# Feed-forward stages: h turned unscaled, the norm's root applied to the gate tiles and in the final addition

**Profile.** How to read it: one execution, slowest core, us unless ns; L and a number is a source line. 1 busy time by engine, 2 the same in 40 slices (tenths; PEclk the granted TensorE clock), 3 DMA queues, 4 the chain that set the end, 5 groups by cost and what they waited for, 6 DMA issues and landing times.

```text
span 2986.9 us, 54746 instructions
## 1 busy us (share of the span) xinstructions
PE 2928.5 (98%) x18452; PEld 2598.6 (87%) x18452; DVE 2124.6 (71%) x3656; ACT 1498.2 (50%) x2410; POOL 680.0 (23%) x443
## 2 busy tenths in 40 slices
PE   8999999999999999999999999999999999999998
PEld 7888888888878888899999988888899999988887
DVE  6667566766766667758986677777758996767776
ACT  4455444444554445445555544455545555554544
POOL 0002100000021002117877400000207877500000
PEclk9998999999999999999999999999999999999999
DMA  6545455555473554457887677776446888777775
GB/s 222 190 161 180 153 167 186 174 183 189 148 233 113 184 187 152 157 173 199 198 211 189 176 247 262 243 240 203 163 163 191 196 209 197 176 235 266 239 244 189
DMA packets 255982, 581.52 MB, mean 195 GB/s; under 512 B 61336, under 2 KB 127168, under 8 KB 255344
## 3 DMA queue, kind: packets, MB, share of 16 engines
q1 hardware_dynamic: 210656, 547.94, 56.8%
q0 software_dynamic: 45200, 31.93, 6.9%
HBM read 542.92 MB, written 36.84 MB: 194 GB/s over the span
## 4 chain that ended last, share of the span: by engine, by line
PE 81%; DVE 10%; ACT 4%; issue 2%; DMA 2%; POOL 1%; SPq 0%; DVEq 0%; ACTq 0%
PE acc L785 31%; PE work L721 26%; PE work L731 9%; PE work L733 5%; DVE wsp L457 4%; PE acc L1205 2%; PE acc L849 2%; ACT wsp L454 2%; DMA ring<-in_stream 2%; PE acc L1342 1%; ACT scratch L1421 1%; PE work L1127 0%; POOL st L584 0%; DVE scratch L2033 0%; PE work L1242 0%
## 5 line engine op out<-in xcount | busy, mean ns | idle before, releaser
L457 DVE TENSOR_TENSOR wsp<-ring,wsp 128x1024 fp32r<-128x1024 f32 x908 | 1105.2, 1225 | 568.7 <-ACT wsp L454 564.4
L454 ACT ACTIVATE wsp<-ring 128x1024 fp32r<-128x1024 f32 x944 | 984.9, 1052 | 506.1 <-PE work L721 251.8
L721 PE MATMUL work<-xsp,wsp 128*128 128x256 f32 x7872 | 971.7, 285 | 6.2 <-DVE wsp L457 3.2
L721 PEld LDWEIGHTS work<-xsp,wsp 128*128 128x128 f32 x7872 | 953.8, 192 | 11.2 <-DVE wsp L457 4.5
L785 PE MATMUL acc<-wsp,hsp 128*128 128x512 f32 x4128 | 955.4, 390 | 6.6 <-DVE hsp L2676 4.7
L785 PEld LDWEIGHTS acc<-wsp,hsp 128*128 128x128 f32 x4128 | 767.8, 188 | 171.1 <-issue 4.4
L731 PE MATMUL work<-xsp,wsp 128*128 128x512 f32 x1408 | 503.7, 400 | 6.5 <-DVE xsp L1861 5.0
L688 POOL DMA_INDIRECT second_dram<-rows_sb,spots x256 | 465.8, 1819 | 148.4 <-issue 90.8
L733 PE MATMUL work<-xsp,wsp 128*128 128x256 f32 x1408 | 395.8, 281 | 0.0
L731 PEld LDWEIGHTS work<-xsp,wsp 128*128 128x128 f32 x1408 | 265.4, 188 | 74.6 <-DVE xsp L1861 6.1
L584 POOL TENSOR_TENSOR st<-st,mhalf 128x1 f32<-128x1 f32 x24 | 20.6, 862 | 1356.4 <-DVE st L1881 805.0
(11 more groups left out here) (355 smaller groups left out, 2138.1 us busy)
## 6 DMA issues: line engine op xcount, KB each, us to landing
ring<-in_stream SPq DMA_DIRECT2D x944, 512.0 KB
back<-second_dram SPq DMA_DIRECT2D x256, 128.0 KB, 3.2
second_dram<-back POOLq DMA_DIRECT2D x32, 512.0 KB, 13.3
second_dram<-arena SPq DMA_DIRECT2D x184, 64.0 KB
rows_sb<-in_rows POOLq DMA_DIRECT2D x10, 512.0 KB, 6.4
second_dram<-acts SPq DMA_DIRECT2D x72, 64.0 KB
second_dram<-rows_sb,spots POOLq DMA_INDIRECT x256
h_saved_dram<-h POOLq DMA_DIRECT2D x2, 1024.0 KB, 5.0
```

What stands on the lines that cost most here:

```text
L454: self.eng.activation(dst[:, 0, :], src, ACT.Copy).then_inc(high_done, 1)
L457: self.eng.tensor_tensor(dst[:, 1, :], src, dst[:, 0, :].bitcast(F32), ALU.subtract)\
L721: mm = pe.matmul(out_, lhsT=w[:, a, 128 * c:128 * c + 128], rhs=xsp[:, b, c, :], start=(c == 0 and n == 0), stop=(c == DC - 1 and n == 2))
```

**Old kernel.**

- runs, us: 2989.1, 2991.7, 2992.09 (median 2991.7)
- profiled execution, us: 2988.89, of which the span of the core is 2986.9
- busy share of the span: PE 98%, PEld 87%, DVE 71%, ACT 50%, POOL 23%
- mean granted TensorE clock: 0.995

**Reference program.**

```
h = h + 0.5 * swiglu(rmsnorm(h, gain))
rmsnorm(x, gain) = x * rsqrt(mean(x * x) + 1e-6) * gain
swiglu(x)        = (silu(x @ w_gate) * (x @ w_up)) @ w_down      # 1024 -> 2816 -> 1024
```

**Change tried.** TensorE turns `h` itself, quarter by quarter as the additions finish (`raw_xT`, `h_quarter`); the fillers go in these stages. The fourth square stands behind the copies of the turned pieces in ScalarE's stream, and the sums and the root come behind `x_lows` in VectorE's. Squares are scaled by 1/16 instead of 1/32 and epsilon by 4, so the root is half of the norm's. After gate and up of tile 0, TensorE spreads the root along the rows of a 128x256 tile (two matmuls of a repeated column with the identity), and ScalarE copies it, times 2, to `root_row`. VectorE multiplies every gate sum by `root_row` before Silu (`gate_scale`). The half root is the factor of the final addition in place of 0.5. The splitting of the fourth weight unit moves ahead of the first Silu. The mixers' own norm keeps the old way.

```diff
+        root_row = xs[:, 1, 0:T]
...
+            def raw_xT(part, before):
+
+                G = Pairs(part, "xT")
+                for q in range(4):
+                    G.claim(pe, q)
+                for b in range(NB):
+                    for c in range(DC):
+                        if c % (DC // 2) == 0:
+                            h_quarter(pe, before, b, c // (DC // 2))
+                        mm = pe.transpose(G.bank(c)[:, 128 * b:128 * b + 128], h[:, b, 128 * c:128 * c + 128], ident)
+                        if b:
+                            mm.then_inc(job_done, 1)
+                return G
...
-            def ffn(part, n, tiles):
-                X = norm_xT(part, xs, ("xs_ready", 4 * n - 3), ("xs_ready", 4 * n - 1), 9 if n > 1 else 0)
+            def ffn(part, n, before, tiles):
+                X = raw_xT(part, before)
...
                 gate_up(0)
+                acc_claim(pe, part)
+                pe.wait_ge(ev("rsqrt_ready"), roots_at[part])
+                for b in range(NB):
+                    mm = pe.matmul(ACC[0][:, 128 * b:128 * b + 128], lhsT=st[:, 2 + b:3 + b].to_broadcast([P, P]), rhs=ident,
+                                   start=True, stop=True)
+                mm.then_inc(ev("roots_spread"), 1)
                 gate_up(1)
-                acc_claim(pe, part)
+                pe.wait_ge(ev("root_row_ready"), n)
                 down(0, True, False)
...
             def ffn(part, l, gain, before, tiles):
-                squares(before)
+                for b, n in ((0, 0), (0, 1), (1, 0)):
+                    square(before, b, n, 1.0 / 16)
...
                 x_highs(part, pr1[:, l, gain:gain + 8])
+                square(before, 1, 1, 1.0 / 16)
...
                 def gate(t, it=0):
-                    G.freed(act, 2 * t, it)
+                    act.wait_ge(ev("gate_scaled"), tiles + t + 1 + 2 * it)
...
-                    split.upto(G.u + (3 * t + 1 if t else 2))
+                    split.upto(G.u + (3 * t + 1 if t else 3))
+                    if t == 0:
+                        act.wait_ge(ev("roots_spread"), tiles // FT + 1)
+                        act.activation(root_row, ACC[0][:, 0:T], ACT.Copy, scale=2.0).then_inc(ev("root_row_ready"), 1)
                     gate(t)
...
             def ffn(part, l, gain, tiles):
-                rms(part, pr1[:, l, gain:gain + 8])
                 G = Group(part, "ffn")
+                split.upto(G.u + 1)
+                if part == "ffn10":
+                    dve.wait_ge(first_in, 32)
+                x_lows(part, pr1[:, l, gain:gain + 8])
+                rms_scale(4.0 * EPS1)
...
+                def gate_scale(t, it=0):
+
+                    G.freed(dve, 2 * t, it)
+                    tt(gsum[:, t % 2, :], gsum[:, t % 2, :], root_row, ALU.mult).then_inc(ev("gate_scaled"), 1)
...
                     gate_sum(t)
+                    if t == 0:
+                        split.upto(G.u + 3)
+                        for b in range(NB):
+                            scaled()
+                        dve.wait_ge(ev("root_row_ready"), tiles // FT + 1)
+                    gate_scale(t)
...
                         gate_sum(t, it)
+                        gate_scale(t, it)
...
                 gate_sum(FT - 1)
+                gate_scale(FT - 1)
...
-                add_to_h(part, (G, 3 * FT - 1), 0.5, 1.0)
+                add_block(0, (G, 3 * FT - 1), st[:, 2:3], 1.0)
+                add_block(1, (G, 3 * FT - 1), st[:, 3:4], 1.0)
+                h_added(dve, part)
```

More of the change, by code:

```diff
@@ L479, in acc_claim, with h_quarter @@
                 pe.wait_ge(acc_free, acc_use[part])
+        def h_quarter(eng, before, b, n):
+            if before is None:
+                eng.wait_ge(x_in[b], 16)
+            elif n == 0:
+                eng.wait_ge(ev("h_half"), NB * acc_use[before] + b + 1)
+            elif b == 0:
+                eng.wait_ge(ev("h_first"), acc_use[before] + 1)
+            else:
+                h_added(eng, before)
         def h_added(eng, part):
@@ L577, in build_program @@
         served = [0]
+        roots_at = {}
         def serve(pool, a, times=1):
@@ L623, in _ @@
                 serve(pool, st[:, 3:4])
+                roots_at[f"ffn1{l}"] = served[0]
                 if l == 0:
@@ L633, in _ @@
                 serve(pool, st[:, 3:4])
+                roots_at[f"ffn2{l}"] = served[0]
             h_added(pool, f"mix1{DEPTH - 1}")
@@ L824, in mix1 @@
             def mix1(part, l):
-                X = norm_xT(part, xs, ("xs_ready", 12 * l + 5), ("xs_ready", 12 * l + 7), 9)
+                X = norm_xT(part, xs, ("xs_ready", 4 * l + 1), ("xs_ready", 4 * l + 3), 9)
                 pe.wait_ge(const_in, 48)
@@ L1363, in _ @@
             for l in range(DEPTH):
-                ffn(f"ffn1{l}", 3 * l + 1, 2 * l * FT)
+                ffn(f"ffn1{l}", 2 * l + 1, f"ffn2{l - 1}" if l else None, 2 * l * FT)
                 mix1(f"mix1{l}", l)
-                ffn(f"ffn2{l}", 3 * l + 3, (2 * l + 1) * FT)
+                ffn(f"ffn2{l}", 2 * l + 2, f"mix1{l}", (2 * l + 1) * FT)
             for l in range(DEPTH):
@@ L1406, in head_squares, with square, squares @@
                     ins.then_inc(ev("head_sums"), 1)
-            def squares(before=None):
+            def square(before, b, n, scale):
+                h_quarter(act, before, b, n)
+                s = slice(512 * n, 512 * n + 512)
+                act.activation(xs[:, b, s], h[:, b, s], ACT.Square, scale=scale,
+                               accum_out=st[:, 8 + 2 * b + n:9 + 2 * b + n]).then_inc(ev("sumsq_half"), 1)
+            def squares(before):
                 for b in range(NB):
                     for n in range(2):
[L1412 to L1422, removed]
+                        square(before, b, n, 1.0 / 32)
             normed = [0]
@@ L1875, in rsqrt, with rms_scale @@
                 dve.wait_ge(ev("rsqrt_ready"), asked[0])
-            def rms_scale():
+            def rms_scale(eps=EPS1):
                 for b in range(NB):
@@ L1880, in rms_scale @@
                     dve.wait_ge(ev("sumsq_half"), 2 * root[0])
-                    ts(st[:, 2 + b:3 + b], st[:, 8 + 2 * b:9 + 2 * b], st[:, 9 + 2 * b:10 + 2 * b], EPS1, ALU.add, ALU.add)\
+                    ts(st[:, 2 + b:3 + b], st[:, 8 + 2 * b:9 + 2 * b], st[:, 9 + 2 * b:10 + 2 * b], eps, ALU.add, ALU.add)\
                         .then_inc(ev("square_ready"), 1)
@@ L1894, in rms @@
                         ts(xs[:, b, s], h[:, b, s], st[:, 2 + b:3 + b], None, ALU.mult).then_inc(ev("xs_ready"), 1)
[L1895 to L1903, removed]
+                l = int(part[-1])
+                dve.wait_ge(const_in, 48)
+                dve.wait_ge(ev("w16_high"), l + 1)
+                tt(w16[:, 1, :], pr1[:, l, P_W16:P_W16 + 128], w16[:, 0, :].bitcast(F32), ALU.subtract)\
+                    .then_inc(ev("w16_low"), 1)
+                split.upto(Group(part, "ttk").u + 1)
                 x_lows(part, gain)
@@ L2293, in mix1 @@
                 split.upto(Group(part, "wout1").u + 4)
-                add_to_h(part, (Group(part, "wout1"), 3), 1.0, 1.0)
+                add_block(0, (Group(part, "wout1"), 3), 1.0, 1.0)
+                add_block(1, (Group(part, "wout1"), 3), 1.0, 1.0)
+                h_added(dve, part)
             normed = [0]
```

4 lines of the change are left out of this document (removed).

**Forecast.** VectorE and ScalarE, waiting only for each other, were taken to bound the tile loop. -7.05 (starts) + 3 x 0.81 (tile 0) + 1.5 (first stage) + 43.7 (multiplication) = +40.6 on 2988.89: forecast 3029 us, range 3016 to 3042.

**Outcome.** New time over old: 1.0106, so slower.

| | before | after |
|---|---|---|
| median of four runs, us | 2990.4 | 3021.6 |
| all runs, us | 2989.1 to 2992.09 | 3020.09 to 3024.61 |
| profiled execution, us (its span) | 2988.89 (2986.9) | 3024.61 (3022.7) |

The changed kernel is slower: ratio 1.0106, 95% interval 1.0094 to 1.0118, or 31 us in the medians. The forecast was 3029 with a range of 3016 to 3042.

What follows compares the result with a forecast made beforehand.

Steps and rivals of the forecast that it cites:

- What bounds the kernel: Feed-forward tile loop: VectorE and ScalarE pace each other at 8.40 us, TensorE's own period 8.39, no slack in either.
- The multiplication: Between gate sum and Silu in every tile: lengthens the VectorE-ScalarE loop by the whole step, 43.7 us over four stages.
- 72 x 0.53: Tiles inside the loop: +0.53 us each, 38.2 in all; lower bound 0.43 (single wait), upper 0.61 (Silu's extra 0.08).
- The start: Start of each stage but the first: transposes right behind the last product gain 2.35 us, three times, -7.05 (bounds 1.9, 2.7).
- Tile 0: First tile of the three later stages: waiting for the spread row costs 0.81 us each (bounds 0.3 and 1.3).
- The first stage: No gain at its start; spread row plus table load falling behind the row's copy cost 1.5 us (bounds 0.3, 2.3).
- The last addition: Final addition of a stage: factor from a column instead of a constant, same instruction, no change.
- Hidden: First rival, tile loop: TensorE paces it, so the multiplication costs nothing; 2984 to 2986 us; chance 0.07.
- The clock at the later starts: Second rival, three later starts: without fillers TensorE falls to half rate, 1.9 us each, 5.7 in all, 3035; chance 0.07.
- inside the tiles: Clock rival in the tile loop: new half-microsecond waits make every tile start cold, some 700 us in all; chance 0.02.
- No shorter start: Third rival, stage starts: ScalarE's copies or VectorE's weight unit replace the root, the 7.05 is lost, 3036 us; chance 0.05.
- What would show it: Trace signs: gate sums 8.9 us apart, TensorE waiting some 0.5 per tile, first gate matmul about 3.3 behind last product.

Runs made afterwards that it cites:

- the two experiments above: One-column Silu early in the first stage: added to the changed kernel, 3023.65 us; added to that kernel with ScalarE's third-weight-unit copy moved ahead of Silu, 2976.17 us.

**Why the prediction came out as it did.**

**What bounds the kernel: right, and shown.** The waits of the earlier trace rows decided between two readings, and three runs confirm the one taken: TensorE's work cut changes nothing, one moved copy without any work cut gives 42 us, and with it the waits for TensorE appear. The Trainium skill ("Perfetto Trace Analysis", Identifying the Most-Contended Engine) takes the engine of highest occupancy for the bottleneck. The measurement differs: by weight loads TensorE leads in both kernels, 110.8 of 130 us before and 112.7 of 140 after, VectorE has 86.9 and 96.2 in the same stretches. Yet 0.46 us more in the hand-off between VectorE and ScalarE cost each tile 0.46 us of time, and 0.91 us less of TensorE's work gave nothing.

**The multiplication: right in place, its size too large.** The step that missed is the term 72 x 0.53. Measured +0.46 inside the loop as outside, in all four stages. The prediction gave the new instruction the 0.87 that the product pays behind the up sum; it starts 0.72 behind its sum, which is what the lower bound had supposed (a single wait). (It waits for one thing and the product for three; that this is the reason wasn't tried by itself.) The other half went the other way: Silu pays 0.54 behind the multiplication instead of 0.46, the extra 0.08 that the upper bound had named. Against the forecast that is -0.15 + 0.08 = -0.07, times 72 it is 5.0 us. The end of the stages (+0.46 outside) came as forecast.

**The start: right.** Gain 2.52 for 2.35. The transposes begin behind the last product, and the first gate matmul comes 3.10 us behind their start (401.76 to 404.86), forecast 3.3 behind the last product. The other two starts gain 2.43 and 2.50.

**Tile 0: right, a little less,** 0.72 for 0.81. The spread matmuls delay the next pair by 0.37 (410.61 to 410.98), not 0.5.

**The first stage: too low in the number, about right in what the change put there.** It lost 12.45 - 21 x 0.46 = 2.8 us beyond the multiplications of its later tiles; 1.5 had been forecast, and the bound was 2.3. Of the 2.8, 3 x 0.29 = 0.87 are three more half-rate pairs, and 0.56 is the later first gate matmul, where the prediction took the start of this stage as unchanged. Neither is shown to come from the change. The kernel before with the copy moved has the same streams as the kernel before up to there, and in its trace (timeline)

```profile
9.29 1.06 ACT L454 ACTIVATE wsp<-ring 128x1024 fp32r<-128x1024 f32 x1 [2.35 <-DMA ring<-in_stream]
...
13.73 0.50 PE L731 MATMUL work<-xsp,wsp 128*128 128x512 f32 x1 [1.98 <-DVE xsp L1860]
```

the first gate matmul comes 1.02 later than before and no pair runs at half rate. ScalarE's first weight unit waits there for its transfer until 9.29; before it was 8.26, after the change 8.85. What is left of the 2.8 is 1.36: the table load takes 0.6 of it by the two experiments above, and the 0.76 that remain are about what tile 0 of `ffn20` loses (0.72). So the forecast's 1.5 for row and table load together was about right, though half of the 1.28 was hidden.

**The last addition and the mixers** changed by nothing that can be told: +0.2 and +0.5 for the mixers, -0.8 for all behind the last stage.

**Sum by the traces:** -7.6 (three starts like that of `ffn20`) + 2.2 (three tiles 0) + 2.8 (first stage) + 84 x 0.46 = 38.6, together +36.0; forecast +40.6. (In the first stage's 2.8 are the 1.4 that aren't shown to be the change's.) The forecast has the multiplication 5.0 too high and the shorter starts 0.5 too small; that it has the first stage 1.3 too low takes some of this back. From the traces' 35.7 to the medians' 31.2 it is another 4.5, which lie in the choice of the execution that was profiled: the longest of four after, while that of before (2988.89) lies under its four runs. The forecast started from that low execution; its range starts at 3016, 2 below the 3018 of its own low sum, and nothing hangs on that.

**The rivals.** "Hidden" needed 0.5 us of slack in each tile; the order of ScalarE's copies decided that there was none, and with the copy moved that rival does come true (8.386 with the multiplication in it). The clock at the later starts did not fall: the pairs of `ffn20` are 0.35 apart from the second on (405.32, 405.66, 406.01), and the first two 0.46, before 0.45. Nor did it fall inside the tiles, not even with 0.9 us of waiting in each in the kernel with 8 of 12 matmuls (granted clock 1.00 from 440 to 560 us). The Trainium skill ("TensorE: Matmul & The Clock Gate", HAM oscillation) describes waits for data after which every tile starts cold; no such start is seen in these tiles. "No shorter start" is refuted by the 2.52.

**What would show it:** gate sums 8.86 apart (8.9 forecast); multiplication 0.72 behind the sum (0.8 to 0.9) and Silu 0.54 behind that (0.5); TensorE's wait of half a microsecond per tile at the weight unit is there, but in the weight load's row; the matmul's own row shows 0.2, in 12 tiles of 16.

**What to carry to other kernels.**

Two engines that hand work to each other in a fixed order can set the time while neither is busy for much more than two thirds of it: look at who waits for whom before calling work on either free. If neither waits for the busiest engine, a new step between them can cost its whole length, as here, and it is worth asking first whether an independent instruction can be moved ahead of the one that waits; here that one move turned a loss of 1.1% into a gain of 0.4%. Price a new step by a row that has the same waits, not only the same shape.

**What the hardware showed that was not expected.**

The onset of TensorE's full rate in the first stage changes from one trace to the next, with the same matmuls. Half-rate pairs, about 0.64 us apart instead of 0.35, among the first sixteen: six before, nine after, nine without the multiplication and with 8 of 12 matmuls, five with the multiplication alone, five with the early Silu, five with the copy moved (alone, with 8 of 12 matmuls, or with the early Silu), none in the kernel before with the copy moved. Each kernel has one trace, so these runs don't tell whether the kernel or the single execution decides; six against none, with the same streams up to there, speak for the execution. In some the first pairs run at full rate and then fall back, as in the changed kernel with the early Silu (timeline of TensorE, start and us):

```profile
14.18 0.40 PE L746 MATMUL work<-xsp,wsp 128*128 128x512 f32 x1
14.53 0.60 PE L746 MATMUL work<-xsp,wsp 128*128 128x512 f32 x1
15.15 0.63 PE L746 MATMUL work<-xsp,wsp 128*128 128x512 f32 x1
```

There the granted clock reads 0.72 from 13 to 19 us; in the changed kernel it reads 1.00 in the same stretch although its pairs are 0.64 apart. So of the first microseconds the spacing of the matmuls tells more than that column, and up to 2.6 us (nine pairs by 0.29) of a difference between two traces can come from there. What sets the onset stays open.
